# A hybrid decoder trunk on eight cores: late stores for half the feed-forward weight pairs, later states, D by diagonal matmuls, and the relu's square on ScalarE

**Profile.** The page is one execution under the profiler, slowest core; times in us unless marked ns, Lnnn a source line. Parts: engine busy times, 40 slices in busy tenths (PEclk is TensorE's granted clock), DMA queues, the critical chain, the costliest instruction groups (busy, mean ns, idle before and its releaser), DMA issues.

```text
span 3453.0 us, 60135 instructions; the slowest of 8 cores (3421.1 to 3453.0 us)
## 1 busy us (share of the span) xinstructions
PE 3139.9 (91%) x18496; PEld 1701.7 (49%) x18496; DVE 2099.6 (61%) x3918; ACT 1314.5 (38%) x2955; POOL 316.2 (9%) x526
## 2 busy tenths in 40 slices
PE   5598899977999999997899999998799999999898
PEld 2343445544554454554455444554455444455454
DVE  4565465555676655647485756575567665665753
ACT  4342333343434342434343434334343434343431
POOL 1010000024000000004200000000500000000230
PEclk9699999998999999999999999999899999999999
DMA  9599879988887676978777666787877546465764
GB/s 204 133 231 207 224 188 222 221 220 213 215 207 202 166 208 177 235 199 238 215 203 198 182 182 198 201 226 202 240 217 185 182 141 196 142 201 182 221 202 158
DMA packets 187680, 689.36 MB, mean 200 GB/s; under 512 B 24896, under 2 KB 36128, under 8 KB 185120
## 3 DMA queue, kind: packets, MB, share of 16 engines
q1 hardware_dynamic: 164736, 552.10, 51.2%
q0 software_dynamic: 22640, 133.41, 22.6%
HBM read 731.52 MB, written 127.61 MB: 249 GB/s over the span
## 4 chain that ended last, share of the span: by engine, by line
PE 70%; DMA 14%; DVE 7%; issue 4%; ACT 3%; POOL 1%; SPq 1%; DVEq 0%; ACTq 0%; POOLq 0%
PE bank L626 22%; PE bank L616 22%; PE bank L683 9%; PE bank L791 6%; DMA ring<-wb 3%; PE bank L699 3%; DMA wb<-ring 2%; DMA acc<-ssm 2%; DMA ring<-wf 2%; DVE acc L1245 1%; DMA oss<-acc 1%; PE bank L691 1%; PE bank L648 1%; PE bank L635 1%; DMA cumd<-crow 1%
## 5 line engine op out<-in xcount | busy, mean ns | idle before, releaser
L616 PE MATMUL bank<-h,ring 128*128 128x384 bf16 (+1 forms) x5120 | 1055.4, 352 | 51.7 <-DMA ring<-wb 14.2
L626 PE MATMUL bank<-hid,ring 128*128 128x384 bf16 (+1 forms) x5120 | 1035.3, 353 | 19.3 <-DMA ring<-wf 8.0
L809 ACT ACTIVATE hid<-bank 128x384 bf16<-128x384 f32 (+1 forms) x640 | 339.6, 532 | 1144.7 <-PE bank L616 1139.8
L616 PEld LDWEIGHTS bank<-h,ring 128*128 128x128 bf16 x5120 | 498.8, 99 | 491.7 <-issue 90.0
L626 PEld LDWEIGHTS bank<-hid,ring 128*128 128x128 bf16 x5120 | 504.9, 99 | 461.4 <-issue 47.7
L683 PE MATMUL bank<-hT,ring 128*128 128x384 bf16 (+1 forms) x2560 | 514.7, 351 | 28.0 <-ACT vb L933 13.2
L1102 DVE TENSOR_TENSOR xT<-xT,bank 128x384 f32<-128x384 f32 (+1 forms) x640 | 385.1, 603 | 195.3 <-PE bank L626 186.8
L1092 DVE TENSOR_TENSOR hid<-hid 128x384 bf16<-128x384 bf16 (+1 forms) x640 | 259.2, 407 | 388.2 <-ACT hid L809 385.9
L1245 DVE SCALAR_TENSOR_TENSOR acc<-xe,cvt,acc 128x512 f32<-128x512 bf16 (+2 forms) x480 | 308.7, 644 | 184.5 <-ACT acc L980 149.8
L683 PEld LDWEIGHTS bank<-hT,ring 128*128 128x128 bf16 x2560 | 250.1, 99 | 249.9 <-issue 41.2
L791 PE MATMUL bank<-mixT,ring 128*128 128x384 bf16 (+1 forms) x1280 | 254.8, 347 | 1.3 <-ACT mixT L1057 0.8
(11 more groups left out here) (167 smaller groups left out, 2856.0 us busy)
## 6 DMA issues: line engine op xcount, KB each, us to landing
ring<-wb SPq DMA_DIRECT2D x893, 512.0 KB, 6.0
wb<-wf POOLq DMA_DIRECT2D x96, 512.0 KB, 8.9
cumbc<-cumd SPq DMA_DIRECT2D x68, 512.0 KB, 6.6
wb<-ring SPq DMA_DIRECT2D x47, 512.0 KB, 14.6
wb<-wm POOLq DMA_DIRECT2D x45, 512.0 KB, 8.9
ring<-wf POOLq DMA_DIRECT2D x32, 512.0 KB, 14.2
hT<-ssm POOLq DMA_DIRECT2D x32, 256.0 KB, 8.4
oss<-hT POOLq DMA_DIRECT2D x32, 256.0 KB, 6.8
```

The lines of the kernel that those rows point to most:

```text
L616: ins = mm(bk(s_)[:, 0:n], lhsT=wv(pair, (i % 2) * 1024 + k * 128, 128), rhs=h2[:, k, 0:n], start=(k == 0), stop=(k == 7))
L626: ins = mm(bk(s_)[:, 0:n], lhsT=wv(pair, (i % 2) * 1024 + k * 128, 128), rhs=hid[:, b % 2, k, 0:n], start=(k == 0), stop=(k == 7))
L809: A(hid[:, b % 2, i, 0:n], bk(s_)[:, 0:n], AF.Relu).then_inc(*up("relu", (f, b, i)))
```

**Starting point.**

| what | value |
|---|---|
| median of 3 runs | 3460.89 us (3458.93 to 3477.53) |
| profiled execution | 3454.55 us, span of its slowest core 3453.0 us |
| spans of the cores | 3421.1 to 3453.0 us |
| TensorE matmul busy | 3139.9 us, 91% |
| VectorE busy | 2099.6 us, 61% |
| ScalarE busy | 1314.5 us, 38% |
| GpSimd busy | 316.2 us, 9% |
| matmul groups "up" and "dn" (L616, L626) | 1055.4 and 1035.3 us |
| VectorE's product for D (L1292), 64 | 43.5 us |
| TensorE's one matmul for D (L740), mean | 392 ns |
| TensorE waiting for VectorE's y sum (L1338), at L616, L724, L626 | 14.0, 6.8, 3.1 us |
| TensorE waiting for decT (VectorE, L1305) | 10.1 us |
| TensorE waiting for xact, for vb (ScalarE, L989, L933) | 18.9, 13.2 us |
| TensorE waiting for the state mask (GpSimd, L1533) | 9.5 us |
| TensorE waiting for ring<-wf, at L616, L626 | 10.9, 8.0 us |
| weight copy to DRAM (wb<-ring), 47 issues | 14.6 us to landing |
| DRAM reads and writes | 731.52 MB and 127.61 MB |

**Computes.**

```python
def layer(x, conv_prev, sconv_prev, ssm_prev, g1, w_in, ...):
    proj = rmsnorm(x, g1) @ w_in
    u, v, bgate, cgate, hb, z, xbc, dt_raw = jnp.split(proj, cuts, axis=-1)
    ya = chunk_mlp(gelu(u), gelu(v), w_s, b_s)                 # mixer A
    conv_out, conv_new = causal_dwconv(cgate * hb, conv_prev, conv_w)
    yb = bgate * conv_out                                      # mixer B
    xbc_c, sconv_new = causal_dwconv(xbc, sconv_prev, sconv_w, sconv_b)
    xs, Bm, Cm = jnp.split(silu(xbc_c), ...)                   # mixer C
    dt = softplus(dt_raw + dt_bias)
    y, ssm_new = ssd(xs, dt, -exp(a_log), Bm, Cm, ssm_prev)    # chunks of 128
    y = y + d_skip[:, None] * xs
    yc = rmsnorm(y * silu(z), ssm_norm)
    x = x + concatenate([ya, yb, yc]) @ w_out
    f = jnp.square(jax.nn.relu(rmsnorm(x, g2) @ w_ff1))
    return x + f @ w_ff2
```

**Patch.**

- Half of the feed-forward pairs (those with an odd number when the 15 mixer pairs are counted first) are converted from float32 on GpSimd's queue in block 1 as well, and stored to DRAM in block 1 and not in block 0. The other half and the mixer pairs stay as they were.
- The first state copy moves from slot 0.5 to 2.4 of the sample tile's schedule, and the state multiplies from 1.6 + 0.8 q to 3.3 + 0.75 q; the sample tile's last steps move by one slot.
- The term d_skip * xs came from a VectorE product and one matmul with the identity. Now four matmuls multiply the activations by a diagonal matrix of d_skip, built by VectorE once a layer.
- ScalarE squares the relu in place, in an instruction of its own after the relu; VectorE has no work in an "up" step. The plan's cost table is told so, and with it the spread of all mixer steps changes.

```diff
@@ -164,7 +164,7 @@
     smp = GROUPS[BLOCKS[st[1]][1]]["s"]
     mm, tt, ac = n / 300.0, n * 0.00134 + 0.04, n * 0.0011 + 0.06
     table = {
-        "up": (mm, n * 0.0007 + 0.08, ac), "dn": (mm, tt, 0), "dt": (0.9, 1.6, 0.9), "cum": (0.6, 1.6, 0.9),
+        "up": (mm, 0, 2 * ac), "dn": (mm, tt, 0), "dt": (0.9, 1.6, 0.9), "cum": (0.6, 1.6, 0.9),
         "u": (mm, 0, ac), "v": (1.4, 0, 1.0), "cg": (mm, 0, ac), "hb": (mm, 3 * tt + n * 0.001 + 0.1 + smp, 0), "bg": (mm, tt, 0),
         "z": (1.7, 0, 0.65), "x": (mm, 3 * tt + 0.1 + smp, 2.4 * ac + 0.5 + 0.6 * smp), "xs": (0, 0, ac), "am": (0.4, 0.85, 0),
         "D1": (0, 1.95, 0.25), "T": (0.6, 2.6, 0.4), "D2": (0, 0, 1.05), "D3": (0, 1.4, 0), "Y": (1.0, 1.2, 0),
@@ -222,16 +222,16 @@
         put(0, "D2", m, t)
         put(0, "T", m, t)
         put(0.5, "D3", m, t)
-        put(0.5, "sb0", m, 0)
+        put(2.4, "sb0", m, 0)
         for q in range(16):
             if q + 1 < 16:
-                put(1.5 + 0.8 * q, "sb0", m, q + 1)
-            put(1.6 + 0.8 * q, "sb1", m, q)
-        put(14.5, "Y", m, t)
-        put(15.5, "O1", m, t)
-        put(16.5, "O2", m, t)
-        put(17.5, "O3", m, t)
-        put(18.5, "O4", m, t)
+                put(3.2 + 0.75 * q, "sb0", m, q + 1)
+            put(3.3 + 0.75 * q, "sb1", m, q)
+        put(15.5, "Y", m, t)
+        put(16.5, "O1", m, t)
+        put(17.5, "O2", m, t)
+        put(18.5, "O3", m, t)
+        put(19.5, "O4", m, t)
         b = 1
     for t in range(nt - (1 if G["s"] else 0)):
         if t not in first:
@@ -479,7 +479,11 @@
         return BLOCKS[m][0], i if kind == "m" else MIXP + i
     slot = {p: i % RING for i, p in enumerate(P.pairs)}
 
-    casting = lambda pair: pair[1] == 0
+
+    late = lambda i: i >= MIXP and i % 2 == 1
+    wi = lambda pair: pair[2] if pair[0] == "m" else MIXP + pair[2]
+    casting = lambda pair: pair[1] == 0 or (pair[1] == 1 and late(wi(pair)))
+    storing = lambda pair: casting(pair) and pair[1] == int(late(wi(pair)))
     landed_name = lambda pair: ("w_cast%d" if casting(pair) else "w_landed%d") % slot[pair]
 
     with ExitStack() as st:
@@ -503,7 +507,7 @@
         decT = SB("decT", [128, 2, 1024], BF16)
         xdt = SB("xdt", [128, 2, 512], BF16)
         xdtd = SB("xdtd", [128, 2, 512], BF16)
-        xsD = SB("xsD", [128, 512], BF16)
+        diagD = SB("diagD", [128, 2, 512], BF16)
         cbm = SB("cbm", [128, 2, 256], BF16)
         btok = SB("btok", [128, 2, 256], BF16)
         y1 = SB("y1", [128, 512])
@@ -580,7 +584,6 @@
-        xsD_of = lambda m, t: xe[:, 0, 0:512] if is_sample(m, t) else xsD[:]
@@ -736,11 +739,14 @@
                         else:
                             pe.wait_ge(*at("zeroed", BLOCKS[m][0]))
                     own(yd)
-                    pe.wait_ge(*at("xsD", (m, t)))
-                    mm(bk(yd)[:], lhsT=identb, rhs=xsD_of(m, t), start=True, stop=False)
+                    pe.wait_ge(*at("diagD", BLOCKS[m][0]))
+                    pe.wait_ge(*at("xdt", (m, t)))
+                    for c in range(4):
+                        mm(bk(yd)[:, c * 128:(c + 1) * 128], lhsT=xact[:, c, t * 128:(t + 1) * 128], rhs=diagD[:, BLOCKS[m][0] % 2, c * 128:(c + 1) * 128],
+                           start=(c == 0), stop=False, skip_group_check=True)
                     pe.wait_ge(*at("decT", (m, t)))
                     for hd in range(8):
-                        ins = mm(bk(yd)[:, hd * 64:(hd + 1) * 64], lhsT=dec_of(m, t)[:, hd * 128:(hd + 1) * 128], rhs=xdt_of(m, t)[:, hd * 64:(hd + 1) * 64], start=False, stop=(hd == 7))
+                        ins = mm(bk(yd)[:, hd * 64:(hd + 1) * 64], lhsT=dec_of(m, t)[:, hd * 128:(hd + 1) * 128], rhs=xdt_of(m, t)[:, hd * 64:(hd + 1) * 64], start=False, stop=(hd == 7), skip_group_check=True)
                     ins.then_inc(*up("bank_full", yd))
                     if not is_sample(m, t):
                         for g in range(2):
@@ -807,6 +813,8 @@
                         act.wait_ge(*at("bank_full", ("dn", f - 1, b + 2, 7)))
                     act.wait_ge(*at("bank_full", s_))
                     A(hid[:, b % 2, i, 0:n], bk(s_)[:, 0:n], AF.Relu).then_inc(*up("relu", (f, b, i)))
+                    act.wait_ge(*at("relu", (f, b, i)))
+                    A(hid[:, b % 2, i, 0:n], hid[:, b % 2, i, 0:n], AF.Square).then_inc(*up("hid", (f, b, i)))
                 elif kind == "sq1":
                     _, m, k = s_
                     l, g = BLOCKS[m]
@@ -1084,13 +1092,7 @@
             h.memset(Zb[:], 0.0).then_inc(*up("cleared", 0))
             for s_ in P.steps:
                 kind = s_[0]
-                if kind == "up":
-                    _, f, b, i = s_
-                    n = GROUPS[BLOCKS[f][1]]["n"]
-                    v_ = hid[:, b % 2, i, 0:n]
-                    dve.wait_ge(*at("relu", (f, b, i)))
-                    TT(v_, v_, v_, ALU.mult).then_inc(*up("hid", (f, b, i)))
-                elif kind == "dn":
+                if kind == "dn":
                     _, f, b, i = s_
                     g = BLOCKS[f][1]
                     n = GROUPS[g]["n"]
@@ -1233,6 +1235,11 @@
                             w3 = wmT[:, v, :].rearrange("p (h t) -> p h t", h=4)
                             ins = TT(w3, w3, sub(cm_U[v], 0, [[0, 4], [1, 128]]), ALU.mult)
                         ins.then_inc(*up("mix_weights", l))
+
+                        for c in range(4):
+                            dc = cvcol("dk", l, c)
+                            ins = TS(diagD[:, l % 2, c * 128:(c + 1) * 128], identb, cvt[:, dc:dc + 1], None, ALU.mult)
+                        ins.then_inc(*up("diagD", l))
                 elif kind == "x":
                     _, m, c = s_
                     l, g = BLOCKS[m]
@@ -1279,17 +1286,11 @@
                     if is_sample(m, t):
 
                         dve.wait_ge(*at("ya", (m, t)))
-                        dve.wait_ge(*at("conv", (m, 7)))
-                    elif t:
-                        dve.wait_ge(*at("bank_full", ("YD", m, t - 1)))
-                    if is_sample(m, t):
-                        pass
                     elif t >= 2:
                         dve.wait_ge(*at("bank_full", ("ST", m, t - 2)))
                     elif m:
                         dve.wait_ge(*at("bank_full", ("YD", m - 1, last_tile(m - 1))))
                     TT(h8(xdt_of(m, t)), x3, bc(dtt[:], t * 8), ALU.mult).then_inc(*up("xdt", (m, t)))
-                    TT(h8(xsD_of(m, t)), x3, bc(small[:, l % 2, :], 16), ALU.mult).then_inc(*up("xsD", (m, t)))
                     dve.wait_ge(*at("dtde", m))
                     TT(h8(xdtd_of(m, t)), x3, bc(dtde[:], t * 8), ALU.mult).then_inc(*up("xdtd", (m, t)))
 
@@ -1357,7 +1358,7 @@
-                    if casting(gone):
+                    if storing(gone):
@@ -1379,7 +1380,7 @@
                     if not casting(new):
                         queue.append((gone, new))
                 for p in P.uses.get(s_, ()):
-                    if casting(p) and p not in used:
+                    if storing(p) and p not in used:
                         used.add(p)
                         l, i = wsrc(p)
                         sp.wait_ge(*at(landed_name(p), p))
@@ -1481,7 +1482,7 @@
-                    pool.wait_ge(*at("xsD", (m, last_in(m))))
+                    pool.wait_ge(*at("xdt", (m, last_in(m))))
@@ -1537,7 +1538,7 @@
-                        pool.wait_ge(*at("xsD", ((l - 1) * NG - 1, last_in((l - 1) * NG - 1))))
+                        pool.wait_ge(*at("xdt", ((l - 1) * NG - 1, last_in((l - 1) * NG - 1))))
@@ -1567,7 +1568,7 @@
         for l in range(1, DEPTH):
             seen = [wsrc(p)[1] for p in P.pairs if (p[0] == "m" and p[1] == l * NG) or (p[0] == "f" and p[1] == l * NG)]
             cast_order += [(l, i) for i in seen if i < MIXP] + [(l, i) for i in seen if i >= MIXP]
-        first_pair = lambda i: ("m", 0, i) if i < MIXP else ("f", 0, i - MIXP)
+        first_pair = lambda i: ("m", 0, i) if i < MIXP else ("f", int(late(i)), i - MIXP)
         cast_no = {li: n for n, li in enumerate(cast_order)}
 
 
@@ -1639,6 +1640,7 @@
+        put("dk", l, np.repeat(f(d_skip)[l], 64))
```

More of the change, by code:

```diff
@@ L45, in _cv_layout @@
     c = 0
-    for nm, n in (("g1", 8), ("g2", 8), ("cw", 6), ("sw", 32), ("sb", 8)):
+    for nm, n in (("g1", 8), ("g2", 8), ("cw", 6), ("sw", 32), ("sb", 8), ("dk", 4)):
         lay[nm] = (c, n)
```

**After the run.** The edit hardly moved the run time (-0.42%).

The changed kernel takes 0.9958 of the time of the one before, with a 95% interval of 0.9942 to 0.9973: about 14 us of 3461. Its median is 3446.51 us over 20 executions, against 3464.58 over 20 of the kernel before. Medians in this document include executions in which one die ran at a lower clock; the ratios leave those out, and where a trace has such a die, its other four cores alone are compared.

A forecast was written before the change was run, and what follows sets the result against it. TensorE, busy 3139.9 of 3453.0 us, was taken to bound the kernel, so the sum was over its waits: 3461 - 35 (states) - 8 (lighter VectorE) + 15 (fuller ScalarE) + 5 (pairs) = 3438 us, range 3400 to 3478.

The forecast's parts named there:

- the half per cent or more that I held likeliest: Whole kernel: faster by over 0.5%, chance 0.53; within 0.5% 0.30, slower by over 0.5% 0.17.
- the four terms: Whole kernel, from 3461 us: later states -35, waits for y sums and decT -8, fuller ScalarE queue +15, pairs +5.
- 35 us from the later states: TensorE's state matmul and mask waits (44.9 + 21.1 and 9.5 us): starting copies almost two slots later returns about half.
- the lighter VectorE: TensorE's waits for late y sums (14.0 + 6.8 + 3.1 us) and decT (10.1): about 8 us saved.
- The fuller ScalarE: ScalarE's queue, 355 us more work, ahead of waits for xact (18.9 us) and vb (13.2): 15 us charged.
- the two waits that I named: Waits behind ScalarE's fuller queue: xact, 18.9 us, and vb, 13.2 us.
- The pairs: Blocks 0 and 1: 16 stores of 0.5 MB move to block 1 with 16 float32 loads; 5 us lost net.
- D on TensorE: One 512-column matmul (392 ns) becomes four of 128 at 103 ns each; TensorE's work changes by under 2 us.
- The strongest way to the other side: Block 1: extra bytes outrun DMA, TensorE stalls 50 us for weights, about 3485 us; no chance of its own given.
- The 30 us that I called free for DMA: Block 1's free DMA time, a tenth of the block, against some 80 us of added traffic.

**Why the time came out inside the range and the sum behind it did not hold.**

The forecast was 3438 us, 23 below the 3461 of before, in a range of 3400 to 3478; the measured gain is 0.42% (0.27 to 0.58%), about 14 us. The direction and the range were right, and the gain was a little smaller than the half per cent or more that I held likeliest. Of the four terms, two were wrong. The largest, 35 us from the later states, brought nothing that could be measured, and the lighter VectorE was put too small; that a sum built on them still came within 10 us is luck.

In what follows, block and layer times are means of eight cores in one traced execution of each kernel, and layers 1 to 3 run from the end of the fifth block's feed-forward to the end of the last one. Two traces of programs that do the same in these layers differed by up to 4.8 us there.

**The main cause.** The part of the change that brings the gain is the one that moves the relu's square from VectorE to ScalarE and, with it, spreads the mixer steps anew. That part alone gave 0.9958 (0.9941 to 0.9976) of the time before, about 14 us less. The complete change with only that part taken back gave 0.9997 (0.9964 to 1.0031), no gain that shows; its interval just touches that of the complete change, 0.9942 to 0.9973. With D alone by diagonal matmuls the kernel took 0.9979 (0.9956 to 1.0002), and with the complete change but D as before 0.9946 (0.9923 to 0.9969).

How that part gains is shown less well. TensorE's idle time in layers 1 to 3, by the engine or the DMA that ended it (us, mean of eight cores; pauses under 0.15 us are left out):

| kernel | layers 1 to 3 | idle | VectorE | ScalarE | GpSimd | DMA |
|---|---|---|---|---|---|---|
| before | 2393.0 | 134.4 | 41.8 | 68.6 | 17.0 | 6.6 |
| square moved, new spread, nothing else | 2381.2 | 123.8 | 29.9 | 83.1 | 9.4 | 0.5 |
| D by diagonal matmuls, nothing else | 2380.1 | 124.0 | 38.5 | 65.3 | 16.9 | 3.2 |
| complete change | 2373.6 | 118.6 | 26.2 | 82.1 | 8.7 | 0.9 |
| complete, square and spread as before | 2375.8 | 121.8 | 47.1 | 61.4 | 13.3 | 0.0 |

The moved square takes 11.9 us off the waits for VectorE and puts 14.5 on those for ScalarE; what is left of the gain stands under GpSimd and DMA. So a lighter VectorE is not by itself the explanation. The new spread of the steps is the rival, and no run has it with the square left on VectorE: which of the two brings the 14 us stays open.

Do the parts overlap? In the traces they do. Alone, the moved square won 11.8 us in layers 1 to 3 and D 12.9, together 24.7, where the complete change won 19.4; taken back singly, they cost 2.2 and 1.1. The timed runs agree for D, which wins nothing on top of the rest, and not for the square, which is worth about the same alone (0.42%) and last (0.39%). The traced execution of the kernel with the square taken back was the fastest of its five, 3434.83 us against 3443.07 to 3458.03, so I trust the timed runs more there.

**The states.** I took 35 us for starting the state copies later, half of TensorE's 66 us of waits at the state matmul. That step failed. Later states alone gave a ratio of 1.0007 (0.9981 to 1.0034), and the changed kernel without them 0.9952 (0.9920 to 0.9984), no worse than with them. With the later states alone the waits for ScalarE's copy, GpSimd's copy and the mask fell by 12.7 us (mean of the cores), and the waits for VectorE's y sum and its yc, which now came later, rose by 11.9: the time was only moved. The wait for ScalarE's copy, the largest, hardly fell, 44.9 to 42.3 us. I had read it as ScalarE being late. One step further back, ScalarE's copy itself waited for the state DMAs, 51.9 and 30.9 us before and 62.9 and 34.2 in the changed kernel. A chain that waits for its loads all along would not be helped by a later start of its first link; that fits, but no run changed the loads.

**The lighter VectorE.** I took 8 us from the waits for the y sums and decT. This term was too small: as means of the cores these waits fell from 27.1 to 14.3 us and from 10.6 to 9.8, 13.6 in all. The moved square did the first (14.5 with it alone), D without the moved square the second (3.8 with D alone). I took the D product's 43.5 us and the squares' 259.2 for work off the path, since VectorE was idle for 39% of the span. For D alone, with every step of TensorE in its place, the four sample stretches (feed-forward work beside which the sample tile's mixer runs) were 4.3, 2.9, 4.5 and 1.5 us shorter in the trace, which points to some of VectorE's work there being on the path. Which part of D did it, the operation or the waits that its buffer had brought, was not separated.

**The fuller ScalarE.** ScalarE got 355 us more by the forecast and 348 by the page. I charged 15 us, and TensorE's waits for ScalarE rose by 14.5 over the whole span (119.3 to 133.8, mean of the cores). The size fits, the place does not. Of the two waits that I named, the one for xact at the transposes fell from 18.9 to 7.8 us, and the one for vb went from 13.2 to 16.1 on the slowest core and stayed as a mean (15.7 and 15.6). What grew was the wait for xact at the sum matmul, 10.2 to 21.2, that for zs, 4.6 to 9.6, and, with the square moved and nothing else, that for the state copy, 44.9 to 59.2 as a mean. The in-place square takes 523 ns on 384 columns and 630 on 512. The Trainium skill, "ScalarE: Activation LUTs", section "What ACT_TABLE_LOAD costs", gives 186 ns + 0.833 ns per column for an ACTIVATE with immediate scale and bias, which makes an estimate of 506 and 612 ns; the trace agrees within 18 ns. The same page of the Trainium skill, section "Rules for kernel authors", says to use VectorE and not ScalarE for relu and multiplication. By single operations this trace bears that out, as the square of 384 columns was 397 ns on VectorE; for the kernel, the move to ScalarE with the new spread was the part that won time.

**The pairs.** The late pairs are the half of the feed-forward weights that is stored one block later. I took 5 us lost, and the runs put it at 4 and at 14: with the late pairs alone the kernel took 1.0013 (0.9989 to 1.0037) of the time before, and the changed kernel without them 0.9917 (0.9871 to 0.9963) against 0.9958 with them. The intervals do not settle the size. By this pair of ratios the other three parts would have won 0.8%, and the pairs gave half of it back. The exchange is clear and larger than its sum: block 0 ended 22.8 us sooner, blocks 1 and 2 took 27.4 and 5.3 us longer, and the pairs alone gave 23.7, 21.4 and 8.1. It is DMA traffic: TensorE's waits for DMA in block 1 went from 6.7 to 27.9 us (22.4 with the pairs alone), and with 11 conversions of later weights kept out of block 1, that block took 163.8 us in place of 198.9, and a weight load landed in 6.5 us in place of 15.0. The next three blocks then took 31 us more, so moving the traffic about won nothing either.

**D on TensorE.** I forecast under 2 us more. The 272 matmuls of 128 columns took 28.8 us, where the 68 of 512 had taken 27.6.

The strongest way to the other side, TensorE stalling 50 us for weights in block 1, did happen at about half its size (27.4 us longer, 21.2 of them in waits for DMA), but block 0 paid for it. The 30 us that I called free for DMA there are 18% of the block and not a tenth, as its DMA share was 0.82 before.

**What to carry to other kernels.**

Before moving a wait, follow it back one more step, to see whether the engine named is itself waiting for a load, and look at what the move delays: here 12.7 us less of some waits came back as 11.9 more of others. When an engine is off the path on average, look at the stretches where its queue is long. Parts of a change can do the same work, so undo them one at a time and also try each alone. When work moves to another engine and the plan is told so, run the new plan by itself too; without that run the two cannot be told apart. Where DMA is at 80% or more through several blocks, as here, moving traffic from one block to the next can move the stall with it, so mark the end of each block on all cores and compare those, and check a trace against its own timed runs: the traced execution may be their fastest or their slowest.

**What the runs showed that I had not expected.**

- The cores drew apart in block 1 of the changed kernel. Their feed-forward of block 1 ended between 529 and 547 us, though all had ended block 0 between 335 and 343; in the kernel before, block 1 ended between 528 and 539. With the conversions kept out of block 1 the ends lay between 495 and 507 us. The time is that of the slowest, so part of the price of traffic may be this spread. The Trainium skill, "HBM Reference", section "Specifications (TRN2)", says that the two cores of a domain share its bandwidth; no run here shows whether the spread comes from that.
- In the changed kernel a store of weights landed in 20.3 us between 340 and 540 us, which is its block 1, and a load in 15.0; with the 11 conversions kept out of block 1, in 11.8 and 6.5 in the same 200 us, while the bytes moved rose from 40.69 to 44.67 MB. The second kernel was about 40 us further on at the end of that stretch, and had 45 loads in it for 31.
- The four 128-column matmuls that replace one of 512 columns took 106 ns each of TensorE's busy time (28.8 / 272), against 392 ns for the one: 0.42 us a tile for 0.39. In the sample tiles the one had taken 632 ns.
- The moved square, with its new spread, also exchanged time between blocks 0 and 1 without any late pair: block 0 took 8.0 us less and block 1 9.3 more.
